# The second sum of weight blocks made by an accumulating load, behind the third's on the same queue

## The chip, the cores and the metric

The kernel runs on one core of a Trainium2 chip. The metric is the time of one execution on the device, in microseconds (us); lower is better. The engines are called PE (TensorE matmul; its weight loads are PEld), DVE (VectorE), ACT (ScalarE), POOL (GpSimd) and SP (SyncE, which here only issues DMAs).

## What is computed

The reference is an encoder trunk with two layers over 256 tokens of width 1024, in float32. Each layer has two feed-forward stages around a mixer (attention and pooling). The change lies in the feed-forward stages alone:

```python
def swiglu(h, w_gate, w_up, w_down):
    return (jax.nn.silu(h @ w_gate) * (h @ w_up)) @ w_down

for l in range(DEPTH):                      # DEPTH = 2, D_MODEL = 1024, D_FF = 2816
    x = x + 0.5 * swiglu(rms_norm(x, ffn1_norm[l]), ffn1_w_gate[l], ffn1_w_up[l], ffn1_w_down[l])
    ...                                     # the mixer
    x = x + 0.5 * swiglu(rms_norm(x, ffn2_norm[l]), ffn2_w_gate[l], ffn2_w_up[l], ffn2_w_down[l])
return rms_norm(x, final_norm)
```

## The kernel before

**Number format.** Every weight tile comes into SBUF as float32 (`w_raw`), ACT rounds it to the matmul format (`w_hi`), DVE subtracts to get the rest (`w_lo`), and PE makes three products for each tile: high by high, high by low, low by high (lines 1397, 1398, 1400). A tile ("unit") has 128 partitions by 2048 words, 1 MB, and comes by two DMAs of 512 KB. ACT and DVE work on it in two halves of 1024 words (lines 627 or 643, and 984); PE waits for the low half of each quarter as it comes to it.

**Chunks and pairs.** The 2816 columns of the feed-forward are cut into 11 chunks of 256. The half of `w_gate` and `w_up` rows that goes with the first or the second 512 features of x is one unit. Seven chunks are computed plainly. Four chunks go as two pairs, in a loop of two bodies (`ff_body`, j = 0 and 1). With two layers of two stages each there are eight bodies. A pair of chunks times two token tiles times two feature halves would be eight block products of 512 by 512; the body makes seven (the Winograd form of Strassen's scheme), from sums of weight blocks and sums of x blocks. PE's order in a body is: an ordinary chunk, a down product, then the products A11 (weights in slot e), S1 (slot f), A12 (slot a), S4 (slot b), S2 (slot e again), a down product (24 matmuls), S3 (slot f again), A22 (slot a again), then the rest. Each of the seven has 12 matmuls.

**The three sums.** With chunks i + 1 and i + 2 (i = 4j + 2) and their feature halves 0 and 1, slot e is loaded with block (i + 2, 0), f with (i + 1, 0), b with (i + 1, 1), a with (i + 2, 1).

- The first sum, e += f, is made by DVE (`add_units`, line 1131); f's S1 operand is rounded out of e.
- The second sum, e += b, is made by DVE too (called at line 1158), after the low halves of b are done; it is rounded into `w_hi_e` (line 773) and is S2's operand.
- The third operand of S3 is f + block (i + 1, 1). That sum is an accumulating load from DRAM, two DMAs of 512 KB issued by POOL (`add_load`, line 506) once the first sum has read f.
- The last sum, a += e, is DVE's (line 1170) and gives A22's operand.

**Order.** Every engine's queue is in order, and the order is written out by hand. DVE's order around the change is: first sum, low half of f, of a, a gate, low half of b, second sum, low half of d, of e, `gt_lo`, a combination, low half of f, a gate, last sum. ACT's order is: rounding of f, a, a SiLU, b, d, two copies out of PSUM (`copy_m`), rounding of e (second sum), `gt_hi`, rounding of f (third sum), a SiLU, rounding of a (last sum). SP loads b again, with block (i + 3, 0), when the semaphore `sum_ready` says that the second sum has read b (line 421). POOL's `weight_sums` holds the accumulating load; `gather_rows`, a gather of bias rows to DRAM, stands behind it in two of the eight bodies.

Of the kernel before, what the change touches and what calls it, by code (L numbers as in the profile page):

```python
# [52 lines left out]
SLOT_E, SLOT_F = 3, 4  # L53
# [50 lines left out]
def trunk(nc, x, ffn1_norm, ffn1_w_gate, ffn1_w_up, ffn1_w_down, mix_norm, w_in, rpb, w_pool,  # L104
# [8 lines left out]
    with ctx:  # L113
# [3 lines left out]
        def sem(name):  # L117
            return ctx.enter_context(nc.semaphore(name))
# [97 lines left out]
        lo_ready = [sem(f"lo_ready{s}") for s in range(SLOTS)]  # L216
# [12 lines left out]
        x_lo_ready = sem("x_lo_ready")  # L229
        s_summed = sem("s_summed")  # L230
        sum_ready = sem("sum_ready")
        t3_loaded = sem("t3_loaded")
        m_ready = sem("m_ready")
        m_copied = sem("m_copied")
# [21 lines left out]
        gu_ready = [sem(f"gu_ready{t}") for t in range(TT)]  # L256
# [39 lines left out]
        def unit_no(layer, stage, slot, k):  # L296

            return layer * UNITS_PER_LAYER[slot] + (UNITS_BEFORE[stage][slot] + k)
# [17 lines left out]
        def ord_no(layer, ff, i):  # L316

            return ff_no(layer, ff) * N_ORDINARY + i

        def pair_no(layer, ff, j):  # L320

            return ff_no(layer, ff) * BODIES + j
# [25 lines left out]
        def _(sp):  # L348
# [41 lines left out]
            def load_ff(layer, ff, weights, begun=0):  # L390
                a, b = ff["g"]
                d, e, f = ff["d"], SLOT_E, SLOT_F

                def free(slot, k):
                    wait_raw_free(slot, unit_no(layer, ff["stage"], slot, k))

                for i in range(begun, 3):
                    for h, slot in enumerate((a, b)):
                        free(slot, i)
                        load_gate_up(layer, weights, i, h, slot)  # L400
                    if i == 1:
                        free(d, 0)
                        load_down(layer, weights, 0, d)

                sp.wait_ge(gu_ready[0], ord_no(layer, ff, 0) + 1)
                with sp.Fori(0, BODIES) as j:
                    i = 4 * j + 2
                    n = pair_no(layer, ff, j)
                    free(d, 3 * j + 1)
                    load_gate_up(layer, weights, i + 2, 0, e)  # L410
                    free(b, 3 * j + 2)
                    load_down(layer, weights, i - 1, d)
                    free(f, 3 * j)
                    load_gate_up(layer, weights, i + 1, 0, f)
                    free(a, 3 * j + 3)
                    load_gate_up(layer, weights, i + 2, 1, a)
                    free(b, 3 * j + 3)
                    load_gate_up(layer, weights, i + 1, 1, b)
                    free(d, 3 * j + 2)
                    load_down(layer, weights, i, d)  # L420
                    sp.wait_ge(sum_ready, 3 * n + 2)
                    load_gate_up(layer, weights, i + 3, 0, b)
                    free(f, 3 * j + 2)
                    load_gate_up(layer, weights, i + 3, 1, f)
                    free(d, 3 * j + 3)
                    load_down(layer, weights, i + 1, d)
                    sp.wait_ge(sum_ready, 3 * n + 3)
                    load_down(layer, weights, i + 2, e)
                    free(a, 3 * j + 5)
                    load_gate_up(layer, weights, i + 4, 0, a)  # L430
                    free(e, 3 * j + 3)
                    load_gate_up(layer, weights, i + 4, 1, b)
                free(b, 3 * BODIES + 2)
                load_down(layer, weights, LAST - 1, d)
                free(a, 3 * BODIES + 3)
                load_down(layer, weights, LAST, a)
# [40 lines left out]
        def _(pool):  # L477
# [23 lines left out]
            def add_load(layer, weights, i, a, slot, done):  # L501

                dst = w_raw[slot][:, :].rearrange("p (k m c) -> p k m c", k=4, m=2)
                for m, w in enumerate(weights):
                    src = w[layer, a * 512:(a + 1) * 512, i * FC:(i + 1) * FC]
                    pool.dma_start(dst[:, :, m, :], src.rearrange("(k p) c -> p k c", p=P),
                                   accum_op=ALU.add, max_dma_last_dim=4096).then_inc(done, 16)

            def weight_sums(layer, ff, weights, j):

                f = SLOT_F
                pool.wait_ge(sum_ready, 3 * pair_no(layer, ff, j) + 1)
                pool.wait_ge(raw_ready[f], raw_count(f, raw_no(layer, ff["stage"], f, 2 * j)))
                add_load(layer, weights, 4 * j + 3, 1, f, t3_loaded)

            def gather_rows(layer):

# [62 lines left out]
        def _(act):  # L580
# [56 lines left out]
            def sum_hi(slot, raw, ready, used):  # L637

                act.wait_ge(*ready)
                act.wait_ge(*used)  # L640
                for h in range(2):
                    part = slice(h * HALF, (h + 1) * HALF)
                    nc.scalar.activation(w_hi[slot][:, part], w_raw[raw][:, part], ACT.Copy
                                         ).then_inc(hi_ready[slot], 2)
# [108 lines left out]
            def ff_body(layer, ff, j):  # L753
                a, b = ff["g"]
                d, e, f = ff["d"], SLOT_E, SLOT_F
                i = 4 * j + 2
                n = pair_no(layer, ff, j)

                def plain(slot, raw, m, used=None):
                    split_hi(slot, raw, raw_no(layer, ff["stage"], raw, m), used)  # L760

                plain(d, d, 3 * j + 1, (down_used, down_no(layer, ff, i)))
                plain(e, e, 2 * j, (g0_used, ord_no(layer, ff, 2 * j + 1) + 1))
                store_gt_hi(layer, ff, i - 1)
                silu_of(layer, ff, 2 * j + 2, 0)
                sum_hi(f, e, (sum_ready, 3 * n + 1), (gu_ready[1], ord_no(layer, ff, 2 * j + 1) + 1))
                plain(a, a, 2 * j + 3, (g0_used, ord_no(layer, ff, 2 * j + 2) + 1))
                silu_of(layer, ff, 2 * j + 2, 1)
                plain(b, b, 3 * j + 3)
                plain(d, d, 3 * j + 2, (down_used, down_no(layer, ff, i + 1)))  # L770
                copy_m(BANK_X, 7 * n + 1, p1)
                copy_m(BANK_Z, 7 * n + 2, m5)
                sum_hi(e, e, (sum_ready, 3 * n + 2), (m_ready, 7 * n + 1))
                store_gt_hi(layer, ff, i)
                sum_hi(f, f, (t3_loaded, 32 * n + 32), (m_ready, 7 * n + 2))
                act.wait_ge(combined, 7 * n + 1)
                silu_pair(c11, 0, 0)
                sum_hi(a, a, (sum_ready, 3 * n + 3), (m_ready, 7 * n + 3))
                plain(e, b, 3 * j + 4, (m_ready, 7 * n + 5))
                act.wait_ge(combined, 7 * n + 4)  # L780
                silu_pair(p1, 0, 1)
                plain(f, f, 2 * j + 1, (m_ready, 7 * n + 6))
                act.wait_ge(combined, 7 * n + 6)
                silu_pair(m5, 1, 0)
                plain(b, d, 3 * j + 3, (m_ready, 7 * n + 4))
                act.wait_ge(combined, 7 * n + 7)
                silu_pair(u, 1, 1)
                plain(d, e, 2 * j + 1, (down_used, down_no(layer, ff, i + 2)))
                store_gt_hi(layer, ff, i + 1, 1)
                silu_of(layer, ff, 2 * j + 3, 0)  # L790
                store_gt_hi(layer, ff, i + 2)
                plain(a, a, 2 * j + 4, (m_ready, 7 * n + 7))
                silu_of(layer, ff, 2 * j + 3, 1)
                plain(b, b, 3 * j + 5, (down_used, down_no(layer, ff, i + 3)))
# [176 lines left out]
        def _(dve):  # L971
# [149 lines left out]
            def ff_body(layer, ff, j):  # L1121
                a, b = ff["g"]
                d, e, f = ff["d"], SLOT_E, SLOT_F
                i = 4 * j + 2
                n = pair_no(layer, ff, j)
# [4 lines left out]
                def add_units(into, other):  # L1130
                    nc.vector.tensor_tensor(w_raw[into][:, :], w_raw[into][:, :],
                                            w_raw[other][:, :], ALU.add).then_inc(sum_ready, 1)
# [20 lines left out]
                gate(layer, ff, 2 * j + 2, 1)  # L1153
                lo(b, 3 * j + 3, b)

                dve.wait_ge(sum_ready, 3 * n + 1)
                dve.wait_ge(lo_ready[f], 4 * unit_no(layer, ff["stage"], f, 3 * j) + 5)
                add_units(e, b)
                lo(d, 3 * j + 2, d)
                lo(e, 3 * j + 1, e)  # L1160
                store_gt_lo(layer, ff, i)
# [3 lines left out]
                lo(f, 3 * j + 1, f)  # L1165
                gate_pair(c11, gated, 0, 0, 4 * n + 1)

                dve.wait_ge(sum_ready, 3 * n + 2)
                dve.wait_ge(lo_ready[a], 4 * unit_no(layer, ff["stage"], a, 3 * j + 3) + 5)
                add_units(a, e)  # L1170
                dve.wait_ge(m_ready, 7 * n + 5)
# [722 lines left out]
```

## Time and profile before

| | us |
|---|---|
| median of 3 runs | 921.59 (921.36 to 921.64) |
| the profiled execution, its own time | 921.39 |
| its span, first to last instruction | 919.6 |
| PE busy | 906.5 (99%) |
| DVE busy | 703.5 (77%) |
| ACT busy | 540.1 (59%) |
| POOL busy | 47.0 (5%) |

Busy time of PE is modelled: matmuls are pipelined, and one that lasts 0.39 us is followed by the next after 0.23 us. The granted TensorE clock is 0.999 over the span. Of the 180.76 MB that DMAs move, 165.43 go by SP's queue (q1) and 11.22 by POOL's (q0), among them the eight accumulating loads.

### The profile page before, as it was taken

To read this page: it belongs to the slowest core of one execution; us is meant where nothing else is said; L and a number is where in the kernel's file an instruction comes from. 1 tells how busy PE (TensorE), PEld (TensorE's weight loads), DVE (VectorE), ACT (ScalarE), POOL (GpSimd) and SP (SyncE) were. 2 spreads that over 40 slices of the span, in tenths; PEclk is the share of its full clock that TensorE was granted. 3 is DMA by queue.
4 is the path that set the end of the run, shared out by engine and by line. 5 is a ranking of instruction groups with operands and counts; after the bars stand their busy time and mean duration, and the time that the engine had idled before them with its cause. 6 is when DMAs were issued, how large, how long until landed. Compare 5 with 4: busy or idle time off the path is not lost.

```text
span 919.6 us, 12693 instructions
## 1 busy us (share of the span) xinstructions
PE 906.5 (99%) x4217; PEld 741.1 (81%) x4217; DVE 703.5 (77%) x946; ACT 540.1 (59%) x793; POOL 47.0 (5%) x78
## 2 busy tenths in 40 slices
PE   8999999999999999999999999999999999999997
PEld 6788888887778788888887888888877887888886
DVE  5899688459757898697488987965787588968944
ACT  7765466457638566555385655544675476656633
POOL 1010010010001010100010101010100001001000
PEclk9999999999999999999999999999999999999999
DMA  7876757755245857775268577676434277676631
GB/s 251 302 193 242 274 110 260 240 174 183 92 136 168 290 110 277 237 222 183 91 227 277 127 277 227 207 212 235 138 143 143 82 271 215 217 261 161 246 114 46
DMA packets 131101, 180.76 MB, mean 197 GB/s; under 512 B 7664, under 2 KB 107296, under 8 KB 131056
## 3 DMA queue, kind: packets, MB, share of 16 engines
q1 hardware_dynamic: 117744, 165.43, 52.2%
q0 software_dynamic: 9984, 11.22, 7.4%
q10 hardware_dynamic: 3328, 3.54, 1.2%
q8 instruction: 25, 0.41, 0.2%
q14 instruction: 20, 0.16, 0.1%
HBM read 179.11 MB, written 2.07 MB: 197 GB/s over the span
## 4 chain that ended last, share of the span: by engine, by line
PE 89%; DVE 5%; ACT 3%; DMA 1%; issue 1%; SPq 1%; POOLq 0%; ACTq 0%; POOL 0%; DVEq 0%
PE ps L1397 27%; PE ps L1400 26%; PE ps L1398 26%; PE ps L1506 2%; DVE w_lo L984 1%; PE ps L1458 1%; PE ps L1407 1%; PE ps L1408 1%; DVE xs_lo L1071 1%; PE ps L1480 1%; PE ps L1696 1%; ACT w_hi L634 1%; ACT w_hi L627 1%; PE ps L1712 1%; PE ps L1724 1%
## 5 line engine op out<-in xcount | busy, mean ns | idle before, releaser
L984 DVE TENSOR_TENSOR w_lo<-w_raw,w_hi 128x1024 fp32r<-128x1024 f32 x184 | 216.6, 1218 | 97.2 <-ACT w_hi L627 96.7
L627 ACT ACTIVATE w_hi<-w_raw 128x1024 fp32r<-128x1024 f32 x168 | 167.2, 1049 | 94.3 <-PE ps L1400 94.3
L1397 PE MATMUL ps<-w_hi,gt_hi 128*128 128x512 f32 (+1 forms) x356 | 138.9, 390 | 0.0
L1398 PE MATMUL ps<-w_lo,gt_hi 128*128 128x512 f32 (+1 forms) x356 | 137.7, 387 | 0.0
L1397 PE MATMUL ps<-w_hi,xs_hi 128*128 128x512 f32 x288 | 114.5, 398 | 4.9 <-DVE w_lo L984 4.9
L1400 PE MATMUL ps<-w_hi,xs_lo 128*128 128x512 f32 x288 | 112.4, 390 | 0.0
L1398 PE MATMUL ps<-w_lo,xs_hi 128*128 128x512 f32 x288 | 112.3, 390 | 0.0
L1397 PE MATMUL ps<-w_hi,xt_hi 128*128 128x512 f32 x272 | 110.0, 404 | 0.2 <-DVE xt_lo L1009 0.2
L1400 PE MATMUL ps<-w_hi,gt_lo 128*128 128x512 f32 (+1 forms) x356 | 109.9, 387 | 0.0
L1398 PE MATMUL ps<-w_lo,xt_hi 128*128 128x512 f32 x272 | 106.1, 390 | 0.0
L1400 PE MATMUL ps<-w_hi,xt_lo 128*128 128x512 f32 x272 | 101.1, 391 | 0.0
L995 DVE SCALAR_TENSOR_TENSOR w_lo<-w_raw,gains,w_hi 128x512 fp32r<-128x512 f32 x128 | 88.0, 745 | 15.7 <-ACT w_hi L634 13.3
L634 ACT ACTIVATE w_hi<-w_raw,gains 128x512 fp32r<-128x512 f32 x120 | 76.6, 714 | 4.9 <-PE ps L1400 4.8
L1400 PEld LDWEIGHTS ps<-w_hi,gt_lo 128*128 128x128 f32 x356 | 66.8, 188 | 13.7
L1397 PEld LDWEIGHTS ps<-w_hi,gt_hi 128*128 128x128 f32 x356 | 66.9, 188 | 13.6 <-DVE gt_lo L1051 0.4
L1398 PEld LDWEIGHTS ps<-w_lo,gt_hi 128*128 128x128 f32 x356 | 66.9, 188 | 13.2
L1397 PEld LDWEIGHTS ps<-w_hi,xs_hi 128*128 128x128 f32 x288 | 54.1, 188 | 17.2 <-DVE w_lo L984 6.6
L1400 PEld LDWEIGHTS ps<-w_hi,xs_lo 128*128 128x128 f32 x288 | 54.1, 188 | 11.6
L1398 PEld LDWEIGHTS ps<-w_lo,xs_hi 128*128 128x128 f32 x288 | 54.2, 188 | 10.6
L1397 PEld LDWEIGHTS ps<-w_hi,xt_hi 128*128 128x128 f32 x272 | 51.1, 188 | 14.1 <-issue 3.0
L1400 PEld LDWEIGHTS ps<-w_hi,xt_lo 128*128 128x128 f32 x272 | 51.0, 188 | 11.0
L1398 PEld LDWEIGHTS ps<-w_lo,xt_hi 128*128 128x128 f32 x272 | 51.2, 188 | 8.9
(151 smaller groups left out, 1488.7 us busy)
## 6 DMA issues: line engine op xcount, KB each, us to landing
w_raw<-in_ffn_w_down_dram SPq DMA_DIRECT2D x72, 512.0 KB, 5.4
w_raw<-in_ffn_w_gate_dram SPq DMA_DIRECT2D x62, 512.0 KB, 4.2
w_raw<-in_ffn_w_up_dram SPq DMA_DIRECT2D x62, 512.0 KB, 5.3
w_raw<-in_w_in_dram SPq DMA_DIRECT2D x32, 512.0 KB, 4.7
w_raw_f<-in_ffn_w_gate_dram SPq DMA_DIRECT2D x16, 512.0 KB, 5.3
w_raw_f<-in_ffn_w_up_dram SPq DMA_DIRECT2D x16, 512.0 KB, 6.2
w_raw_e<-in_ffn_w_down_dram SPq DMA_DIRECT2D x16, 512.0 KB, 7.0
w_raw<-in_w_out_dram SPq DMA_DIRECT2D x16, 512.0 KB, 5.1
```

Source lines behind the costliest of these rows:

```text
L627: nc.scalar.activation(w_hi[slot][:, part], w_raw[raw][:, part], ACT.Copy).then_inc(hi_ready[slot], 2)
L634: nc.scalar.activation(w_hi[slot][:, part], w_raw[raw][:, part], ACT.Copy, scale=g).then_inc(hi_ready[slot], 1)
L984: nc.vector.tensor_tensor(w_lo[slot][:, part], w_raw[raw][:, part], w_hi[slot][:, part].bitcast(F32), ALU.subtract).then_inc(lo_ready[slot ...
L995: nc.vector.scalar_tensor_tensor(w_lo[slot][:, part], w_raw[slot][:, part], g, w_hi[slot][:, part].bitcast(F32), ALU.mult, ALU.subtract).t ...
L1071: nc.vector.tensor_tensor(xs_lo[:, 2 * t:2 * t + 2, :, :].rearrange("p o k q -> p (o k q)"), normed[:, t, :], xs_hi[:, 2 * t:2 * t + 2, :, ...
L1397: nc.tensor.matmul(o, hi, wh, start=start, stop=False)
L1398: nc.tensor.matmul(o, hi, wl, start=False, stop=False)
L1400: last = nc.tensor.matmul(o, lo, wh, start=False, stop=bool(stop))
L1407: nc.tensor.matmul(out, hi, w_hi_part, start=start, stop=False)
L1408: nc.tensor.matmul(out, hi, w_lo_part, start=False, stop=False)
L1458: last = nc.tensor.matmul(ps[:, bank, :], xt_lo[:, 0, 4 * a + k, :], w_hi[slot][:, k * BANK:(k + 1) * BANK], start=False, stop=(a, k) == ( ...
L1506: last = nc.tensor.transpose(ps[:, 6, (k * TT + t) * P:(k * TT + t + 1) * P], source[:, t, k * P:(k + 1) * P], ident[:, :])
```

## The change

The second sum becomes an accumulating load as well. DVE's second `add_units` and its two waits go. POOL, behind the two DMAs of the third sum, waits until f's low half has been read out of e, and issues two more accumulating DMAs that add block (i + 1, 1) from DRAM onto e. ACT's rounding of e waits for their semaphore `t2_loaded` in place of `sum_ready`, and so does DVE's last sum. SP loads b again as soon as b's low halves are done. `sum_ready` now counts two sums a body in place of three.

```diff
@@ load_ff (SP)
                     load_down(layer, weights, i, d)
-                    sp.wait_ge(sum_ready, 3 * n + 2)
+                    free(b, 3 * j + 4)
                     load_gate_up(layer, weights, i + 3, 0, b)
                     free(f, 3 * j + 2)
                     load_gate_up(layer, weights, i + 3, 1, f)
                     free(d, 3 * j + 3)
                     load_down(layer, weights, i + 1, d)
-                    sp.wait_ge(sum_ready, 3 * n + 3)
+                    sp.wait_ge(sum_ready, 2 * n + 2)
                     load_down(layer, weights, i + 2, e)
@@ weight_sums (POOL)
-                f = SLOT_F
-                pool.wait_ge(sum_ready, 3 * pair_no(layer, ff, j) + 1)
+                e, f = SLOT_E, SLOT_F
+                pool.wait_ge(sum_ready, 2 * pair_no(layer, ff, j) + 1)
                 pool.wait_ge(raw_ready[f], raw_count(f, raw_no(layer, ff["stage"], f, 2 * j)))
                 add_load(layer, weights, 4 * j + 3, 1, f, t3_loaded)
+                pool.wait_ge(lo_ready[f], 4 * unit_no(layer, ff["stage"], f, 3 * j) + 5)
+                add_load(layer, weights, 4 * j + 3, 1, e, t2_loaded)
@@ ff_body (ACT)
-                sum_hi(f, e, (sum_ready, 3 * n + 1), (gu_ready[1], ord_no(layer, ff, 2 * j + 1) + 1))
+                sum_hi(f, e, (sum_ready, 2 * n + 1), (gu_ready[1], ord_no(layer, ff, 2 * j + 1) + 1))
...
-                sum_hi(e, e, (sum_ready, 3 * n + 2), (m_ready, 7 * n + 1))
+                sum_hi(e, e, (t2_loaded, 32 * n + 32), (m_ready, 7 * n + 1))
                 store_gt_hi(layer, ff, i)
                 sum_hi(f, f, (t3_loaded, 32 * n + 32), (m_ready, 7 * n + 2))
                 act.wait_ge(combined, 7 * n + 1)
                 silu_pair(c11, 0, 0)
-                sum_hi(a, a, (sum_ready, 3 * n + 3), (m_ready, 7 * n + 3))
+                sum_hi(a, a, (sum_ready, 2 * n + 2), (m_ready, 7 * n + 3))
@@ ff_body (DVE)
                 lo(b, 3 * j + 3, b)
 
-                dve.wait_ge(sum_ready, 3 * n + 1)
-                dve.wait_ge(lo_ready[f], 4 * unit_no(layer, ff["stage"], f, 3 * j) + 5)
-                add_units(e, b)
                 lo(d, 3 * j + 2, d)
                 lo(e, 3 * j + 1, e)
...
-                dve.wait_ge(sum_ready, 3 * n + 2)
+                dve.wait_ge(t2_loaded, 32 * n + 32)
                 dve.wait_ge(lo_ready[a], 4 * unit_no(layer, ff["stage"], a, 3 * j + 3) + 5)
                 add_units(a, e)
```

## Rows read from the trace of the kernel before

**Rows 1.** The page, part 1: busy us, share of the span, instructions.

```profile
PE 906.5 (99%) x4217; PEld 741.1 (81%) x4217; DVE 703.5 (77%) x946; ACT 540.1 (59%) x793; POOL 47.0 (5%) x78
```

**Rows 2.** Waits of PE (total, times, longest); timeline (start, us) of one of them.

```profile
PE ps L1397 <- DVE w_lo L984: 4.9, 4, 1.4
...
307.99 2.36 DVE L984 TENSOR_TENSOR w_lo<-w_raw,w_hi 128x1024 fp32r<-128x1024 f32 x2 [2.70 <-ACT w_hi L627]
...
309.27 0.50 PE L1397 MATMUL ps<-w_hi,xs_hi 128*128 128x512 f32 x1 [1.18 <-DVE w_lo L984]
```

**Rows 3.** Timeline of PE: first matmuls of S2 (two bodies) and of A22.

```profile
133.17 0.39 PE L1397 MATMUL ps<-w_hi_e,xs_hi 128*128 128x512 f32 x1
...
337.58 0.39 PE L1397 MATMUL ps<-w_hi_e,xs_hi 128*128 128x512 f32 x1
...
348.46 0.39 PE L1397 MATMUL ps<-w_hi,xs_hi 128*128 128x512 f32 x1
```

**Rows 4.** Groups by line, DVE: busy us, mean ns; idle before.

```profile
L1131 DVE TENSOR_TENSOR w_raw_e<-w_raw_e,w_raw 128x2048 f32<-128x2048 f32 x8 | 18.3, 2284 | 0.0
```

**Rows 5.** Timeline of DVE in the third body (FF2 of layer 0, j = 0).

```profile
320.73 2.28 DVE L1131 TENSOR_TENSOR w_raw_e<-w_raw_e,w_raw_f 128x2048 f32<-128x2048 f32 x1
324.26 2.36 DVE L984 TENSOR_TENSOR w_lo_f<-w_raw_e,w_hi_f 128x1024 fp32r<-128x1024 f32 x2 [1.25 <-ACT w_hi_f L643]
...
329.20 2.35 DVE L984 TENSOR_TENSOR w_lo<-w_raw,w_hi 128x1024 fp32r<-128x1024 f32 x2
331.47 2.28 DVE L1131 TENSOR_TENSOR w_raw_e<-w_raw_e,w_raw 128x2048 f32<-128x2048 f32 x1
...
335.94 2.35 DVE L984 TENSOR_TENSOR w_lo_e<-w_raw_e,w_hi_e 128x1024 fp32r<-128x1024 f32 x2
...
346.33 2.35 DVE L984 TENSOR_TENSOR w_lo<-w_raw,w_hi 128x1024 fp32r<-128x1024 f32 x2
```

**Rows 6.** Timeline of POOL: issues of the third sum's load, second and third body.

```profile
115.30 1.38 POOL L506 DMA_DIRECT2D w_raw_f<-in_ffn_w_gate_dram  x1 [56.61 <-DVE w_raw_e L1131]
...
323.31 1.35 POOL L506 DMA_DIRECT2D w_raw_f<-in_ffn_w_gate_dram  x1 [37.28 <-DVE w_raw_e L1131]
324.15 1.84 POOL L506 DMA_DIRECT2D w_raw_f<-in_ffn_w_up_dram  x1
```

**Rows 7.** DMA issues, us to landing, 319 to 343; last line 111 to 135.

```profile
w_raw_f<-in_ffn_w_gate_dram POOLq DMA_DIRECT2D x1, 512.0 KB, 6.3
w_raw_f<-in_ffn_w_up_dram POOLq DMA_DIRECT2D x1, 512.0 KB, 8.3
...
w_raw<-in_ffn_w_up_dram SPq DMA_DIRECT2D x1, 512.0 KB, 4.6
...
w_raw_f<-in_ffn_w_up_dram POOLq DMA_DIRECT2D x1, 512.0 KB, 8.8
```

**Rows 8.** Stretches: busy PE, PEld, DVE, ACT, POOL; last three: PEclk, DMA share, GB/s.

```profile
328.00:329.00 1.00, 1.00 (x6) 0.82 (x5) 1.00 (x2) 1.00 (x2) 0.00 (x0) 1.00 1.26 196
...
337.00:338.00 1.00, 1.00 (x6) 0.84 (x5) 1.00 (x2) 1.00 (x2) 0.00 (x0) 1.00 1.10 388
```

**Rows 9.** Timeline of SP's queue, third body: the load of b.

```profile
333.92 0.38 SPq L357 DMA_DIRECT2D w_raw<-in_ffn_w_gate_dram  x1
334.41 0.45 SPq L357 DMA_DIRECT2D w_raw<-in_ffn_w_up_dram  x1
```

**Rows 10.** Timeline of ACT and DVE, fourth body: rounding of e, its low half.

```profile
397.09 2.00 ACT L643 ACTIVATE w_hi_e<-w_raw_e 128x1024 fp32r<-128x1024 f32 x2
...
398.25 2.36 DVE L984 TENSOR_TENSOR w_lo_e<-w_raw_e,w_hi_e 128x1024 fp32r<-128x1024 f32 x2 [1.08 <-ACT w_hi_e L643]
```

**Rows 11.** PE's timeline at start and end; a late stretch (PEclk third from last).

```profile
1.47 2.93 PE L1833 MATMUL ps<-zeros 128*128 128x512 f32 x6 [1.47 <-DVE zeros L972]
...
5.31 1.77 PE L1843 MATMUL ps<-zeros 128*128 128x512 f32 x4
...
913.52 0.28 PE L1400 MATMUL ps<-w_hi,gt_lo 128*128 128x256 f32 x1
...
917.00:918.00 1.00, 0.00 (x0) 0.00 (x0) 0.00 (x0) 0.00 (x0) 0.00 (x0) 0.65 0.61 240
```

More of the change, by code:

```diff
@@ L231, in trunk @@
         sum_ready = sem("sum_ready")
+        t2_loaded = sem("t2_loaded")
         t3_loaded = sem("t3_loaded")
```

## The prediction

> **What bounds the kernel now.** I read the busy line of the page first: TensorE (PE) is busy 906.5 of 919.6 us, VectorE (DVE) 77% [rows 1]. So only time in which PE stands still can be won, and any new standstill of PE is lost in full. The view of the waits says where PE stands still: behind the low halves of weights, four times, 4.9 us in all [rows 2]. Its longest rows lie ahead of the loops (309.27 is one of the four: the DVE pair of halves that begins at 307.99 lets PE go after its first half), so before the first sum of a body is made. Inside a body PE issues a matmul every 0.23 us without a stop: from the fifth product (S2) at 337.58 to the seventh (A22) at 348.46 are 48 matmuls in 10.88 us [rows 3]. DVE spends 18.3 us on the eight second sums, 2.28 us each [rows 4]: work beside a busy PE, not on the path that sets the end.
>
> Then I asked how tight the data arrive. In the timeline of the third of the eight bodies (FF2 of layer 0, j = 0; a j = 0 body has the tight order) DVE makes the first sum at 320.73, the low half of f from 324.26 to 326.62, b's low half from 329.20 to 331.55, the second sum from 331.47 to 333.75, and e's low half, which S2 needs, from 335.94 [rows 5]. PE takes e at 337.58: the first half of e came at 337.15. There are 0.4 us of slack, no more.
>
> **The change, part by part.** *Removed:* 8 DVE sums of 2.28 us, 18.3 us. PE waits for none of that now, so I count 0. Could it gain? Only what PE waits for DVE, and those four waits [rows 2] lie where no second sum is. A gain is thus bounded by the odd tenth of a microsecond per body, under 1 us in all.
>
> *Added:* eight pairs of accumulating loads into e (T2), issued by GpSimd (POOL) behind the pair into f (T3). When can they land? In that body T3's two DMAs are issued at 323.31 and 324.15 [rows 6] and take 6.3 and 8.3 us to land [rows 7]: T3 is complete at 332.45, 9.14 us after its first issue. T2 must wait until f's low half has been read out of e (326.62); POOL took 0.30 us from the first sum's end (320.73 + 2.28 = 323.01) to its issue, so T2 is issued at 326.92 and 327.76. By then T3's packets own the queue. While T3 streams, the DMA engines move 196 GB/s at a busy share over 1; a plain load gets 388 GB/s at a share of 1.10 [rows 8]. So the accumulating load is bound by the engines, not by its issue, and T2's 1.05 MB (two of 512 KB) adds 1.05 / 0.196 = 5.35 us behind T3: complete at 337.80 if nothing else runs.
>
> But something else does. The second sum's end (333.75) now lets SP load b again, at 333.92 [rows 9]. The diff lets it go from b's low half, which ends at 331.55: issue at 331.72, 2.2 us earlier, in the middle of T2's stream. That load landed 4.6 us after its second issue at 334.41 [rows 7, 9], 339.0; 2.7 us of that are its 1.05 MB at 0.388 MB per us, some 0.4 us a tail (T3's stream too ends about 0.4 us ahead of its landing), so its stream began some 2 us after its first issue. In the changed kernel that is 333.6. T2's stream, begun at about 332.0, has moved 1.6 x 0.196 = 0.31 MB and has 0.74 MB to go. What does the sharing cost? No row shows an accumulating load beside a plain one. Below: nothing, if plain packets fill gaps. Above: all of b goes first, 2.7 us. I take equal bytes, since both move 1 KB packets and both alone keep the engines' share over 1: 0.74 / 0.388 = 1.9 us. T2 is complete at 339.7.
>
> *Moved onto T2:* ScalarE's (ACT's) rounding of e, and behind it in ACT's queue gt_hi of the next chunk, f's rounding and a SiLU; on DVE e's low half and all that follows it. From T2's landing to PE: 0.1 us until ACT goes (an estimate, from the 0.06 us of PE below), 1.16 us from the start of the rounding to that of the low half where DVE waits for it (397.09 to 398.25 [rows 10]), 1.2 us for half of that pair of 2.36, and 0.06 us to PE (307.99 + 1.2 to 309.27, rows 2): 2.5 us. S2 starts at 342.2 in place of 337.58: **a stall of 4.6 us**. What is queued behind (gt_hi, f) is needed by PE 12 and 36 matmuls later (2.7 and 8.2 us) and takes 0.6 and 2 us, so it follows in time; the next sum on DVE is chained behind e's low half, but A22 takes a at 348.46 against a low half that begins at 346.33 and is ready 1.2 us later [rows 3, 5], 0.9 us of slack that moves with the stall. I add nothing there.
>
> The j = 1 bodies have more room, as DVE is ahead there: from T3's issue at 115.30 to S2 at 133.17 are 17.87 us [rows 6, 3], against 14.27 us in the body above. (The other bodies repeat these two distances within 0.2 us, four of each.) T3's second DMA is issued 0.84 us later, as above, and lands after 8.8 us [rows 7], at 124.94; T2 at +5.35 +1.9 = 132.2; S2 at 134.7: a stall of 1.5 us.
>
> *Nothing else:* SP's later loads hang on DVE work behind e and shift with PE; the bias rows that POOL gathers behind the sums, twice, are wanted tens of microseconds later. 16.8 MB of reads are added, all of them in the stretches above.
>
> **The sum.** 4 x 4.6 + 4 x 1.5 = 24.4 us, and 0.1 us a stall for refilling PE's pipe (a matmul after a wait lasts 0.50 us, not 0.39 [rows 2, 3]): 25.2 us. On the profiled execution's own 921.39 us that is 946.6, taken as **947**. The median of the runs shown is 921.59, 0.2 us above the profiled one.
>
> A page of the Trainium skill speaks otherwise, "DMA: Bandwidth & Descriptors", section "Anatomy of one DMA": a fixed 2 us and then bytes at 436 GB/s. An estimate by it for two accumulating pairs (2.1 MB) is 2 + 4.8 us, complete long before e is wanted, and the sum would be 0. T3's rows (9.1 us, 196 GB/s) disagree. The same page's section "Issuing engines are not separate DMA queues" says that DMAs from POOL and SP run on the same engines and interleave, which no row here shows for this pair; by it the 1.9 us are not zero.
>
> **Rivals.**
> 1. *No sharing cost:* T2 at 337.80, stall 340.3 - 337.6 = 2.7 us in j = 0; j = 1: 124.94 + 5.35 + 2.5 = 132.8, ahead of 133.17, none. 4 x 2.7 + 0.4 = 11.2: 932.6. For it: the share over 1 shows that packets overlap. Chance 0.20.
> 2. *T2 streams beside T3*, as if alone: 327.76 + 8.3 = 336.06, stall 1.0 us in four bodies: 925.4. Against it: the same queue. Chance 0.08.
> 3. *Worse:* b's load goes wholly ahead (stalls of 5.4 and 2.3 us, 953), or PE's clock falls in the stall. PE's last matmul starts at 913.52; the granted clock is 0.65 in the slice 917 to 918 [rows 11], so a standstill of some 3.5 us was followed by the lower level, and 4.6 us is longer. At the start the six matmuls from 1.47 took 2.93 us and the four from 5.31 still 1.77 us, 0.44 to 0.49 us each [rows 11], half the later pace; so some 5 us went by at the lower level, which would cost 2.5 us a stall, four times: 957. Chance 0.23.
> 4. *Not slower:* T2 lands like SP's plain load (4.6 us after its second issue, 332.4), before 335.1, the last moment that leaves S2 at 337.58, and then DVE's 18.3 us are free: 921. This is what the formula above would give. It decides the sign: T2's landing within 11.8 us of T3's issue. T3 alone takes 9.14 of these. Chance 0.04.
>
> **How the numbers follow.** The forecast has 0.45. The range 931 to 958 takes in rivals 1 and 3 up to the clock's price, and leaves rivals 2 and 4 and the worst of 3. A measurement of this kernel can tell 0.2% (1.8 us) from no change. Slower by more: forecast and rivals 1 to 3, 0.96. Within: most of rival 4, 0.03. Faster: 0.01.
>
> **What would show it.** Right: PE waits for e's low half (w_lo_e) eight times, 4 to 5 us in j = 0 and 1 to 2 us in j = 1; ACT waits ahead of e's rounding for the DMA into w_raw_e; that pair takes some 12 us from issue to landing; T3's time is unchanged; the load of b takes longer than 4.6 us; the second sum's 18.3 us are gone from DVE and PE's busy time is the same. Wrong: a PE without those waits, T2 landing in under 8 us, a granted clock under 1 in mid-kernel, or stalls at the down products instead.

## The result, and the profile after

The changed kernel takes 952.42 us (median of 4 runs, 948.56 to 956.84) where the kernel before takes 921.5: 1.0336 times as long, 95% interval 1.0316 to 1.0356. The forecast was 947, its range 931 to 958. The profiled execution took 956.84 us, the longest of the four; its span is 955.0 us, 35.4 more than before.

The page says what did not change and what did (parts 1, 3 and 5; a group line gives busy us and mean ns of one, then the idle time ahead of it and what ended most of that):

```profile
PE 916.6 (96%) x4217; PEld 745.9 (78%) x4217; DVE 686.5 (72%) x938; ACT 540.9 (57%) x793; POOL 68.0 (7%) x94
...
q0 software_dynamic: 18432, 19.61, 12.6%
...
L987 DVE TENSOR_TENSOR w_lo_e<-w_raw_e,w_hi_e 128x1024 fp32r<-128x1024 f32 x32 | 37.7, 1219 | 59.5 <-ACT w_hi_e L646 59.5
...
L1397 PE MATMUL ps<-w_hi_e,xs_hi 128*128 128x512 f32 x128 | 54.7, 427 | 24.5 <-DVE w_lo_e L987 24.5
```

PE has its 4217 matmuls, and DVE eight instructions and 17 us less than in [rows 1]: the sums of [rows 4] are gone, and the time is longer all the same. What is new stands in the last line: the group that holds the first matmuls of S2 (w_hi_e with xs_hi) waited 24.5 us, and its mean is 427 ns where it was 395. The waits of PE and of ACT name the chain behind that (us in all, times, longest):

```profile
PE ps L1397 <- DVE w_lo_e L987: 24.5, 6, 6.3
PE ps L1397 <- DVE w_lo L987: 4.9, 4, 1.3
...
ACT w_hi_e L646 <- DMA w_raw_e<-in_ffn_w_up_dram: 46.6, 8, 9.2
```

The second line is the wait of [rows 2], unchanged. The third says where the first comes from: eight times ACT stands ahead of e's rounding until the up half of T2 has landed. Not all of its 46.6 us count, only those 24.5 that reach PE. Over the eight bodies PE's waits are 5.64, 0.56, 6.34, 1.74, 5.79, 0, 4.44 and 0 us, j = 0 and j = 1 in turn.

One body shows all the links, the third, where [rows 5] to [rows 9] were read (timelines of POOL, SP, ACT, DVE and PE: start, duration, then the idle time and its releaser in brackets):

```profile
332.95 1.35 POOL L507 DMA_DIRECT2D w_raw_f<-in_ffn_w_gate_dram  x1 [37.29 <-DVE w_raw_e L1134]
333.79 1.85 POOL L507 DMA_DIRECT2D w_raw_f<-in_ffn_w_up_dram  x1
336.55 1.28 POOL L507 DMA_DIRECT2D w_raw_e<-in_ffn_w_gate_dram  x1 [0.91 <-DVE w_lo_f L987]
337.30 1.84 POOL L507 DMA_DIRECT2D w_raw_e<-in_ffn_w_up_dram  x1
...
341.37 0.38 SPq L358 DMA_DIRECT2D w_raw<-in_ffn_w_gate_dram  x1
341.85 1.64 SPq L358 DMA_DIRECT2D w_raw<-in_ffn_w_up_dram  x1
...
351.29 2.00 ACT L646 ACTIVATE w_hi_e<-w_raw_e 128x1024 fp32r<-128x1024 f32 x2 [9.19 <-DMA w_raw_e<-in_ffn_w_up_dram]
...
352.44 2.36 DVE L987 TENSOR_TENSOR w_lo_e<-w_raw_e,w_hi_e 128x1024 fp32r<-128x1024 f32 x2 [8.98 <-ACT w_hi_e L646]
...
353.72 0.80 PE L1397 MATMUL ps<-w_hi_e,xs_hi 128*128 128x512 f32 x1 [6.34 <-DVE w_lo_e L987]
354.32 0.63 PE L1398 MATMUL ps<-w_lo_e,xs_hi 128*128 128x512 f32 x1
354.74 0.63 PE L1400 MATMUL ps<-w_hi_e,xs_lo 128*128 128x512 f32 x1
355.17 0.63 PE L1397 MATMUL ps<-w_hi_e,xs_hi 128*128 128x512 f32 x1
```

and the landings in that body (KB, us from issue to landing), from 331 to 351 us:

```profile
w_raw_f<-in_ffn_w_gate_dram POOLq DMA_DIRECT2D x1, 512.0 KB, 6.6
w_raw_f<-in_ffn_w_up_dram POOLq DMA_DIRECT2D x1, 512.0 KB, 9.8
w_raw_e<-in_ffn_w_gate_dram POOLq DMA_DIRECT2D x1, 512.0 KB, 10.3
w_raw_e<-in_ffn_w_up_dram POOLq DMA_DIRECT2D x1, 512.0 KB, 13.9
w_raw<-in_ffn_w_gate_dram SPq DMA_DIRECT2D x1, 512.0 KB, 8.3
w_raw<-in_ffn_w_up_dram SPq DMA_DIRECT2D x1, 512.0 KB, 10.3
```

T2's up half lands at 337.30 + 13.9 = 351.20, 18.25 us after T3's first issue; ACT starts 0.1 us later and PE at 353.72, 2.5 us behind the landing. b's load, which took 4.6 us [rows 7], now takes 10.3. And PE's matmuls behind the wait stand 0.43 us apart and not 0.23: the clock has fallen. The stretches show both (busy PE, PEld, DVE, ACT, POOL; then PEclk, DMA share, GB/s; the last two rows are of 2 us):

```profile
344.00:345.00 1.00, 1.00 (x6) 0.80 (x6) 0.00 (x0) 0.00 (x0) 0.00 (x0) 1.00 1.23 196
...
348.00:349.00 1.00, 0.00 (x0) 0.00 (x0) 0.00 (x0) 0.00 (x0) 0.00 (x0) 1.00 1.10 358
349.00:350.00 1.00, 0.00 (x0) 0.00 (x0) 0.00 (x0) 0.00 (x0) 0.00 (x0) 1.00 0.78 253
350.00:351.00 1.00, 0.00 (x0) 0.00 (x0) 0.00 (x0) 0.00 (x0) 0.00 (x0) 1.00 0.22 67
...
354.00:356.00 2.00, 2.00 (x5) 1.54 (x6) 2.00 (x4) 1.67 (x2) 0.00 (x0) 0.50 0.00 0
...
360.00:362.00 2.00, 2.00 (x11) 1.61 (x10) 1.97 (x3) 0.97 (x1) 0.00 (x0) 1.00 0.93 321
```

The stream runs at 196 GB/s, as in [rows 8], until b's packets come in (358 GB/s); then it thins out for more than a microsecond before T2 lands. By queue (q0 is POOL's, with T2; q1 is SP's, with b; packets, MB, share of 16 engines), from 346 to 348 us and then from 348 to 351.3:

```profile
q0 software_dynamic: 199, 0.19, 59.5%
q1 hardware_dynamic: 323, 0.33, 54.9%
...
q1 hardware_dynamic: 662, 0.65, 56.9%
q0 software_dynamic: 45, 0.04, 7.9%
```

Beside b the larger part of the bytes is b's, and T2's last 0.04 MB take the three microseconds before its landing. With PE at rest the granted clock goes to 0.50, 1.2 GHz, and PE works at that for some microseconds.

The bill: 24.5 us of waits, about 1 us that the column of waits leaves out (0.16 us at each of six: a wait is counted from the modelled end of the matmul before, 0.39 us behind its start, where the next would have started after 0.23), and the clock, which was at 0.5 four times (from 72.73, 352.62, 547.18 and 823.66), 20.5 us in all, about 17.3 of them with PE at work again: at half pace 8.7 us lost. That makes 34.2 of the 35.4 us.

### The profile page after: what moved, and what is told of

It reads as the page before. It is cut to its first block, busy times and chain, and to the rows that moved or that the text cites. A ratio compares the mean times of both kernels' runs of the same rounds, so it can differ in the third digit from the quotient of the medians.

```text
span 955.0 us, 12687 instructions
## 1 busy us (share of the span) xinstructions
PE 916.6 (96%) x4217; PEld 745.9 (78%) x4217; DVE 686.5 (72%) x938; ACT 540.9 (57%) x793; POOL 68.0 (7%) x94
## 4 chain that ended last, share of the span: by engine, by line
PE 62%; DMA 12%; DVE 9%; ACT 8%; issue 7%; SPq 1%; POOL 1%; DVEq 0%; ACTq 0%; POOLq 0%
PE ps L1397 18%; PE ps L1400 18%; PE ps L1398 18%; DMA w_raw_e<-in_ffn_w_up_dram 9%; DVE w_lo_f L987 3%; ACT w_hi L630 2%; DMA w_raw_f<-in_ffn_w_up_dram 2%; DVE w_lo L987 1%; PE ps L1506 1%; DVE w_lo_e L987 1%; PE ps L1458 1%; PE ps L1407 1%; PE ps L1408 1%; DVE xs_lo L1074 1%; PE ps L1480 1%
## 5 line engine op out<-in xcount | busy, mean ns | idle before, releaser
L998 DVE SCALAR_TENSOR_TENSOR w_lo<-w_raw,gains,w_hi 128x512 fp32r<-128x512 f32 x128 | 88.1, 745 | 16.4 <-ACT w_hi L637 13.3
L987 DVE TENSOR_TENSOR w_lo_e<-w_raw_e,w_hi_e 128x1024 fp32r<-128x1024 f32 x32 | 37.7, 1219 | 59.5 <-ACT w_hi_e L646 59.5
L1397 PE MATMUL ps<-w_hi_e,xs_hi 128*128 128x512 f32 x128 | 54.7, 427 | 24.5 <-DVE w_lo_e L987 24.5
L1397 PEld LDWEIGHTS ps<-w_hi,xs_hi 128*128 128x128 f32 x288 | 54.1, 188 | 17.2 <-DVE w_lo L987 6.6
L1400 PEld LDWEIGHTS ps<-w_hi,xs_lo 128*128 128x128 f32 x288 | 54.0, 188 | 11.6
L1398 PEld LDWEIGHTS ps<-w_lo,xs_hi 128*128 128x128 f32 x288 | 54.2, 188 | 10.6
```

What stands on the lines that cost most here:

```text
L987: nc.vector.tensor_tensor(w_lo[slot][:, part], w_raw[raw][:, part], w_hi[slot][:, part].bitcast(F32), ALU.subtract).then_inc(lo_ready[slot ...
L998: nc.vector.scalar_tensor_tensor(w_lo[slot][:, part], w_raw[slot][:, part], g, w_hi[slot][:, part].bitcast(F32), ALU.mult, ALU.subtract).t ...
L1397: nc.tensor.matmul(o, hi, wh, start=start, stop=False)
L1398: nc.tensor.matmul(o, hi, wl, start=False, stop=False)
L1400: last = nc.tensor.matmul(o, lo, wh, start=False, stop=bool(stop))
```

## The experiments

The theory: T2 lands late because it goes behind T3 and shares the DMA engines with b's load, and the clock adds to PE's standstill. The questions were how much is b's, how much the queue's, how much the clock's, and whether the order of issue matters. Each run stands beside runs of the kernel before on the same chip (921.75 us beside b late, T2 first, T2 alone and the clock's price, 921.85 beside the others).

**b's load let go only when T2 has landed.** In SP's queue, ahead of the load of b:

```diff
                     free(b, 3 * j + 4)
+                    sp.wait_ge(t2_loaded, 32 * n + 32)
                     load_gate_up(layer, weights, i + 3, 0, b)
```

> The changed kernel, but SP loads slot b again only when the second sum's load (T2) has landed, so that nothing runs beside it. Theory (T2 is late by its place behind the third sum's load, T3, at 196 GB/s, and beyond that by sharing the DMA engines with b's load): T2 lands 14.5 to 15 us after T3's first issue in all eight bodies (in the changed kernel 14.9 to 18.3); PE's wait for e's low half is 2.7 us in the four j = 0 bodies and none in j = 1; the granted clock stays 1.00, as these waits are short; 932 to 935 us. Rival (the late tail belongs to the accumulating queue itself, the plain load has no part in it): T2 lands at 16 to 18 us as before, PE waits 4.4 to 6.3 us in j = 0, over 945 us.

Measured: 940.95 us, ratio 1.0218 (1.0198 to 1.0237). The landings of the third body, then PE's wait in its timeline:

```profile
w_raw_e<-in_ffn_w_up_dram POOLq DMA_DIRECT2D x1, 512.0 KB, 10.9
...
w_raw<-in_ffn_w_up_dram SPq DMA_DIRECT2D x1, 512.0 KB, 4.5
```

```profile
345.25 0.50 PE L1398 MATMUL ps<-w_hi_e,xs_hi 128*128 128x512 f32 x1 [3.31 <-DVE w_lo_e L988]
```

T2's up half takes 10.9 us instead of 13.9. Over the j = 0 bodies T2 lands 14.3 to 15.2 us after T3's first issue, and the waits are 2.45, 3.31, 2.76 and 3.12, 11.6 us in all; in j = 1 there is none. So 11.5 us of the loss (952.42 - 940.95) come from b's load beside T2, and what stays is the queue: T2 behind T3 alone is too late. The time missed what was expected, for the most part because the clock fell here too, in three bodies (10.2 us at 0.50, 5.1 of them lost).

**b's load at the time that it had before.** The changed kernel releases b's load earlier than the kernel before did. Here it waits for d's low half as well, which puts it back to some 10.7 us after T3's issue:

```diff
                     free(b, 3 * j + 4)
+                    free(d, 3 * j + 3)
                     load_gate_up(layer, weights, i + 3, 0, b)
```

> The changed kernel, but SP loads b again when d's low halves are done too, about 10.7 us after T3's first issue, the time at which the kernel before does it (8.4 us in the changed kernel). Theory (what costs is that the load runs beside T2 at all; 2.2 us earlier or later matters little, as its packets move only from some 12 us on): T2 lands at 14.8 to 18 us, waits of 4 to 6 us in j = 0, 947 to 955 us. Rival (the early release of b is the harm): landings as with b held back, 13.8 to 15.5 us, 938 to 943 us.

Measured: 945.60 us, ratio 1.0268 (1.0252 to 1.0284), between what the two accounts expected.

```profile
PE ps L1398 <- DVE w_lo_e L988: 13.9, 5, 4.2
```

The waits are 13.9 us instead of 24.5. The 2.2 us of earlier release are thus worth 952.42 - 945.60 = 6.8 us, more than half of what b's load costs. (The difference of the waits is larger, 10.6 us: these are single executions, of 943.48 and 956.84 us.)

**T2 ahead of T3 on the queue.**

```diff
-                add_load(layer, weights, 4 * j + 3, 1, f, t3_loaded)
                 pool.wait_ge(lo_ready[f], ...)
                 add_load(layer, weights, 4 * j + 3, 1, e, t2_loaded)
+                add_load(layer, weights, 4 * j + 3, 1, f, t3_loaded)
```

> The changed kernel with the two accumulating loads in the other order: T2 onto e ahead, the third sum's (T3) behind it. Theory (the place in the queue is what makes T2 late): T2 lands some 9.2 us after its own first issue, PE's wait for e's low half falls to about 1 us in j = 0 and to none in j = 1; but T3 now lands 18 to 22 us after the first issue, 2 to 5 us later than PE's products after it allow, so that PE waits in its place for f's or a's low half: 930 to 946 us in all. Rival (the place doesn't matter; accumulating loads onto a slot just read are slow by themselves): PE's wait for e's low half stays at 4 to 6 us, 945 us or more.

Measured: 967.49 us, ratio 1.0492 (1.0474 to 1.0509): slower still. The waits of PE, then the chain in the timeline of the third body (DVE, PE):

```profile
PE ps L1397 <- DVE normed L1138: 25.1, 8, 4.6
...
PE ps L1397 <- DVE w_lo_e L987: 4.1, 4, 1.4
```

```profile
358.57 2.36 DVE L987 TENSOR_TENSOR w_lo_f<-w_raw_f,w_hi_f 128x1024 fp32r<-128x1024 f32 x2 [4.98 <-ACT w_hi_f L646]
...
361.25 2.28 DVE L1134 TENSOR_TENSOR w_raw<-w_raw,w_raw_e 128x2048 f32<-128x2048 f32 x1
363.45 0.68 DVE L1138 TENSOR_TENSOR normed<-ps,normed 128x512 f32<-128x512 f32 x1
...
364.19 0.80 PE L1397 MATMUL ps<-w_hi_f,xs_hi 128*128 128x512 f32 x1 [4.42 <-DVE normed L1138]
```

The queue's order, then, and not the operation made T2 late: in the first place it lands 8.5 to 9.5 us after its issue, and the wait for w_lo_e falls to 4.1 us. But now T3 is the second on the queue and lands 16.5 to 18 us after T2's first issue. The new wait is not where it was looked for. S3 needs its PSUM bank back, which a combination on DVE (normed, 363.45) frees, and that stands in DVE's queue behind f's low half, which waits for T3, and the last sum. Each of the two loads finds a deadline that the second place misses. The waits, 29.2 us, are not the whole loss of 45.7: the granted clock was at 0.50 seven times here, 34 us in all.

**T2 alone.** T2 stays a load, and the third sum is made by DVE, at the place where the second stood. SP's load of b waits for that sum, as it did in the kernel before for the second. The main lines of the edit:

```diff
-                add_load(layer, weights, 4 * j + 3, 1, f, t3_loaded)
...
+                dve.wait_ge(sum_ready, 3 * n + 1)
+                add_units(f, b)
```

> One accumulating load in each body, as in the kernel before, but it makes the second sum; the third sum, f += b, is made by DVE at the place where the second stood. DVE has as much work as before. Theory: T2, issued 3.6 us after the first sum's end and alone on its queue, lands 9.2 us after its issue, 12.8 us after the time at which T3 was issued; PE waits about 1.0 us for e's low half in j = 0, none in j = 1; 925 to 928 us. Rival (an accumulating load in place of the second sum is too late in any order, as e is wanted too soon): PE waits 3 us or more, 934 us or more.

Measured: 927.42 us, ratio 1.0057 (1.004 to 1.0074), as expected.

```profile
PE ps L1398 <- DVE w_lo_e L986: 3.4, 4, 1.2
```

With the queue empty T2 lands 8.5 to 9.7 us after its own issue, T3's time. It is still a little late, since it can be issued only when f's low half has left e. And DVE, with as many sums as in the kernel before, loses next to nothing elsewhere (0.5 us of waits for w_lo_f, 0.3 in the changed kernel): a sum on DVE is free here, a load with T2's deadline is not.

**T2 issued later.** POOL waits for a's low half too, ahead of T2, which is then issued 6.1 us after T3 and not 3.6:

```diff
                 pool.wait_ge(lo_ready[f], ...)
+                a = ff["g"][0]
+                pool.wait_ge(lo_ready[a], 4 * unit_no(layer, ff["stage"], a, 3 * j + 3) + 5)
                 add_load(layer, weights, 4 * j + 3, 1, e, t2_loaded)
```

> The changed kernel, with POOL's issue of the second sum's load (T2) held back some 2.3 us more, until a's low half is done (5.9 us after the issue of the third sum's load, T3, in place of 3.6). Theory (T2 waits behind T3's packets, which last 8.5 us, so its own issue isn't the bound): T2 still lands 15 to 18 us after T3's first issue, PE's waits ahead of S2 stay at 4 to 6.5 us in j = 0, 949 to 956 us. Rival (T2 is late because POOL issues it late, after f's low half): every landing comes 2.3 us later, the waits grow by as much in j = 0 and by 2 us in j = 1, 965 us or more.

Measured: 966.41 us, ratio 1.0477 (1.0449 to 1.0504), with waits of 32.3 us in all.

```profile
w_raw_f<-in_ffn_w_up_dram POOLq DMA_DIRECT2D x1, 512.0 KB, 9.8
...
w_raw_e<-in_ffn_w_up_dram POOLq DMA_DIRECT2D x1, 512.0 KB, 10.5
```

In j = 0 T2 lands when it did: 18.5, 17.3, 16.5 and 16.9 us after T3's first issue, against 17.6, 18.3, 17.6 and 16.4. There the stream is the bound, not the issue. In j = 1 it lands 2.2 us later (18.2 against 15.9 on average), by nearly as much as the issue was held (2.5). Neither account had foreseen that the two differ, and why they do stays open. The time is the rival account's (965 us or more) all the same: the waits are 7.8 us longer, and the granted clock was at 0.50 for 30.7 us where the changed kernel has 20.5.

**The clock's price.** PE is given 18 products of zeros, 4.1 us, ahead of S2 in each j = 0 body, in the time in which it would wait; the code of the two bodies is written out for that, and the products go to a bank that is overwritten:

```diff
+                if j == 0:
+                    pe.wait_ge(gated_ready[1], ord_no(layer, ff, 2 * j + 2) + 1)
+                    for _ in range(18):
+                        nc.tensor.matmul(ps[:, BANK_Y, :], zeros[:, 0:P], zeros[:, :], ...)
                 seventh(layer, ff, BANK_Y, e, 3 * j + 1, S2)
```

> The changed kernel with 18 matmuls of zeros (4.1 us at the later pace, their result is written over) ahead of S2's wait in the j = 0 bodies alone, PE's loop written out twice. It measures what the clock costs by itself. Theory (of the 33 us some 9 are the lower granted clock after waits of 4.4 to 6.3 us): PE's standstill ahead of S2 falls to under 2.3 us, the granted clock stays 1.00 after the start, T2 lands as in the changed kernel; 945 to 948 us in every round, 5 to 9 us under the changed kernel's 952.4. Rival (the waits alone make up the loss, the clock's fall is covered): 950 us or more, spread as in the changed kernel (948.6 to 956.8).

Measured: 945.44 us, ratio 1.0256 (1.0225 to 1.0286). The span with the mean granted clock, then PE's wait:

```profile
core 0: 943.8 us, clock 0.998
```

```profile
PE ps L1397 <- DVE w_lo_e L987: 3.9, 4, 1.3
```

T2 still lands 15.7 to 17.2 us after T3's first issue in j = 0, but the granted clock stays at full speed in the bodies (0.998 against 0.988 over the span), and the kernel is 7.0 us faster (952.42 - 945.44). The two profiled spans are further apart, 11.2 us; 4.3 of these are T2's, which came a little earlier in this execution (16.3 us of products at the steady pace and 3.9 of waits make 20.2 of lateness against 24.5), and 6.9 are left for the clock, 8.1 if the 1.2 us are added by which PE's waits for w_lo and w_lo_f are longer here (5.3 and 1.1 against 4.9 and 0.3). So its price is some 7 to 8 us, beside the 8.7 read from the changed kernel's trace. Writing out the loop carries none of this: with waits, products and the stretches at 0.50 left out, the distances between PE's matmuls add up to the same within 0.5 us in the two traces.

**Both.** b's load late, and 8 such products:

> The changed kernel with b loaded again only after T2's landing, and 8 matmuls of zeros (1.8 us) ahead of S2 in the j = 0 bodies: the price of T2's place in the queue without sharing and without the clock. Theory: what stood between 933 us (the waits of 11.6 us alone) and the 940.95 us measured without the filling was the lower clock, which came after waits of 2.8 to 3.3 us too; the clock now stays 1.00, T2 lands at 13.8 to 15.5 us, PE stands still 0.6 to 1.6 us ahead of S2 beside the filling; 933 to 935 us. Rival (the clock's fall costs little here, the rest of the loss lies elsewhere): 938 us or more at a clock of 1.00.

Measured: 938.70 us, ratio 1.0184 (1.0163 to 1.0205), some 4 us over what was expected and within the time of the rival account (938 or more).

```profile
PE ps L1398 <- DVE w_lo_e L988: 4.8, 4, 1.9
```

The waits are 1.24, 0.85, 0.80 and 1.95, and 7.25 us of filling: T2's lateness was 12.1 us here, more than the products were cut for, and the clock fell once all the same, behind the 1.95 us. Against b late alone that is 2.2 us won, where two falls fewer are 3.4. What T2 behind T3 costs without b, and nearly without the clock, is 16.9 us (938.70 - 921.85): those 12.1, 1.7 for the fall and 0.6 for refills; where the rest goes is open.

**The waits that were there before.** [rows 2] names four waits of PE for w_lo ahead of the loops, 4.9 us, which the change leaves alone. In the kernel before ACT stands idle just ahead of them (ACT, 300 to 307 us):

```profile
300.00 0.46 ACT L712 ACTIVATE silu<-ps,rstd 128x256 f32<-128x256 f32 x1
304.93 2.01 ACT L739 ACTIVATE xs_hi<-normed 128x1024 fp32r<-128x1024 f32 x2 [4.46 <-DVE normed L1107]
306.84 1.99 ACT L627 ACTIVATE w_hi<-w_raw 128x1024 fp32r<-128x1024 f32 x2
```

The rounding of a's weights (306.84) is queued behind that of the sums of x, which wait for DVE. The kernel before with the two exchanged:

```diff
-                s_hi(layer, ff)
                 split_hi(a, a, raw_no(layer, stage, a, 2), (g0_used, ord_no(layer, ff, 1) + 1))
+                s_hi(layer, ff)
```

> The kernel before, with two steps of ACT exchanged ahead of the loop: a's rounding (split_hi of unit 2) goes before s_hi, which waits 4.5 us for DVE. Theory (only what PE waits for can be won, and in the kernel before that is four waits of 1.2 to 1.35 us for a's low half at the loops' entry): these four go, 916.5 to 918 us. Rival (a freed wait comes back at the next product, as DVE is behind in the first body): 920 us or more.

Measured: **914.74 us**, ratio 0.9922 (0.9909 to 0.9936), faster than both kernels. In its trace:

```profile
298.97 2.00 ACT L627 ACTIVATE w_hi<-w_raw 128x1024 fp32r<-128x1024 f32 x2
303.53 2.01 ACT L739 ACTIVATE xs_hi<-normed 128x1024 fp32r<-128x1024 f32 x2 [2.56 <-DVE normed L1107]
```

The rounding now fills ACT's idle time, and none of the four waits for w_lo is left among PE's waits. The gain of 7.1 us is more than their 4.9. The profiled spans differ by 6.6 us. At the four places 1.57 to 1.74 us lay between the starts of two matmuls where 0.23 is steady: that makes 5.5, as each wait costs PE some tenths more than its column holds. Where the rest comes from stays open.

## Why the prediction was right, and where it was not

- *DVE's 18.3 us are worth nothing.* Held: DVE is 17 us lighter and nothing on the path came earlier; with a sum back on DVE (T2 alone) the waits for w_lo_f were 0.5 us, against 0.3.
- *T2 goes behind T3 at 196 GB/s; by itself it is complete 14.5 us after T3's first issue.* Held. With b out of the way it landed after 14.3 to 15.2 us in j = 0, 14.8 on average, and T3 itself, complete after 8.67 to 10.66 us, was at most 1.5 us later than the 9.14 of the working. That the load is bound by the engines and not by its issue is borne out in j = 0 alone: held back by 2.5 us (T2 issued later), it landed 2.2 us later in j = 1.
- *From the landing to PE 2.5 us, and nothing queued behind adds to it.* Held: 351.20 to 353.72, and PE has no new wait of weight behind S2.
- *Sharing with b's load costs 1.9 us.* This term was mis-sized. In j = 0 it cost 2.65 us (17.45 us on average against 14.8), the upper bound of 2.7; in j = 1 it cost 1.3 (15.9 against 14.6). The stalls were 5.55 us on average where 4.6 were said, and 0.6 where 1.5 were said. The two errors cancel by luck: 24.5 us of waits against 24.4. Nor did the two loads share equal bytes, as the term assumes: beside T2's 0.19 MB b moved 0.33 (346 to 348 us), and T2's last 0.04 MB took three microseconds.
- *b's release 2.2 us earlier* stood in the working only as a start of the stream; it is worth 6.8 us by itself, waits and clock together.
- *The clock does not fall.* Wrong, and a granted clock under 1 in mid-kernel is one of the prediction's own signs of being wrong. The step that failed is the forecast's sum, which puts the clock at nothing: the row at the kernel's end, where a standstill of some 3.5 us was followed by the lower level, spoke against that for stalls of 4.6 us, as rival 3 says. Rival 3 was held apart from the forecast, and this part of it came true together with it: four stalls of four, at 7.0 us by the run with filled waits, where 10 were said. Shorter standstills than those 3.5 us were followed by the lower level too: over the changed kernel and the runs without filling it came after every wait of 4.1 us or more, after 11 of the 13 between 1.97 and 3.4 us, and after none of those up to 1.74 us. The prediction should have put the clock into the forecast's sum: 947 + 7 is 954, against 956.84 in the profiled execution and 952.42 in the median.
- *Rivals 1, 2 and 4.* Rival 2 (T2 as if alone) is excluded by the changed kernel's landings, and by the run with T2 first and the one with T2 alone: only there is T2 quick. Rival 1 is what b late makes of the kernel: its waits were 11.6 us where the rival gave 10.8. The time is 940.95 and not 932.6; the three falls of the clock are 5.1 us of that, the longer waits 0.8, and some 2 us stay open. Rival 4 set the limit at 11.8 us after T3's issue; in j = 0 T2 took 16.4 at the least.
- *The rule of the Trainium skill.* One accumulating pair alone takes 8.5 to 9.7 us (T2 alone). By the Trainium skill ("DMA: Bandwidth & Descriptors", section "Anatomy of one DMA": a fixed 2 us and then bytes at 436 GB/s) the prediction's estimate had both pairs landed in time; the measurement decides against it here. Holding back a load issued by SP brought one issued by POOL 3.0 us forward. With that the same page of the Trainium skill agrees, section "Issuing engines are not separate DMA queues": DMAs from either engine run on the same DMA engines and interleave.

## What to carry to other kernels

DVE's work beside the busy PE cost nothing here, so moving it to DMA won nothing, and it lost because the transfer missed a deadline: ask for the landing, not the issue, and count what is ahead on the same queue and which loads the edit sets free in its stream. Where standstills of PE like those here come out of the sum (four of 4.4 to 6.3 us cost some 7 us beyond themselves), add the clock's price to them. Before work is moved, look at the waits the bound engine already has: an exchange of two lines in ACT's order was worth 7.1 us, more than the under 1 us by which the prediction bounded the change's gain.

## What the runs showed of the hardware

- A plain load issued beside an accumulating one is slowed as well as slowing it: the two DMAs of b's load took 7.1 to 12.3 us each with T2 in flight (the changed kernel) and 3.5 to 5.6 without (b late), for the same 1.05 MB. In the third body the rate is still T2's own 196 GB/s three microseconds after SP's first issue (344 to 345) and rises to 358 only later; so b's packets begin late. T2 still ends 2.65 us later in j = 0 than without b. In the third body its last 0.04 MB take the three microseconds ahead of the landing, where 0.22 MB come in the last 2.8 us without b (b late, 340 to 342.8).
- The end of such a mixture is slow: 253, 67 and then 39 GB/s in the last three stretches around T2's landing at 351.20. What holds T2's last packets stays open.
- The granted clock went to 0.50 after waits from 1.97 us on, though two of 2.45 and 3.05 us passed without that.
